# One decoder layer on eight cores: another order of loads, and small work moved between engines

## The diff under test

SyncE's list: the tenth pair of `ada` tiles is loaded ahead of the second `w_qo` tile, and `w_qo` tiles 3 to 7 and the last `w_v` pairs ahead of the twelfth `ada` pair and of the `w_out` quarters. GpSimd's list: the second head's taps are added, and value halves 5 and 6 made, before the wait for `rows_ready`, or in the gaps between heads; VectorE keeps half 7 alone. ScalarE scales the sigmoid gates by `out_norm_m` and squares the attention output straight from PSUM, both formerly VectorE's. VectorE does one `ada_sum` instead of three between the attention norm and its product into `cat`, and the other two behind it. TensorE's `ada_product(4, 8)` is cut in two, and the second half goes behind `values(3)`.

```diff
@@ sync
             ada_load(8)
             wqo_load(0)
             wv_load(0)
+            ada_load(9)
             wqo_load(1)
+            wv_load(1)
             wqo_load(2)
-            wv_load(1)
-            ada_load(9)
             ada_load(10)
-            ada_load(11)
-            wout_load(0)
             wqo_load(3)
             wqo_load(4)
             wv_load(2)
+            wqo_load(5)
+            ada_load(11)
+            wqo_load(6)
+            wout_load(0)
+            wqo_load(7)
+            wv_load(3)
             wout_load(1)
-            wqo_load(5)
-            wqo_load(6)
             wout_load(2)
-            wv_load(3)
-            wqo_load(7)
             wout_load(3)
@@ gpsimd
             conv_keys(0)
+            conv_keys(1)
             value_low(3)
             value_low(4)
+            value_low(5)
             pool.wait_ge(S("rows_ready"), 1)
-            for c in range(1, M_HEADS):
-                conv_keys(c)
+            conv_keys(2)
+            conv_keys(3)
+            value_low(6)
             conv_queries()
@@ scalar
+            conv_taps(1)
             value_high(3)
             value_high(4)
-            conv_taps(1)
             conv_silu(0)
+            value_high(5)
             conv_taps(2)
-            value_high(5)
             conv_silu(1)
@@
                 ins = A(mo[:, c, :], mo_turned(c), ACT.Sigmoid, bias=cols[:, C_MO + c:C_MO + c + 1])
-                ins.then_inc(S("mo_ready"), 1)
+                own.did(ins)
             conv_silu(3)
+            own.settle()
+            for c in range(M_HEADS):
+                A(mo[:, c, :], mo[:, c, :], ACT.Copy, scale=cols[:, C_OUTM + c:C_OUTM + c + 1]).then_inc(S("mo_ready"), 1)
@@
             prob_out(3)
+            act.wait_ge(S("o_dot"), PAIRS)
+            A(att_sq[:, :, :], value_bank[:, 0:PAIRS * A_DH].rearrange("p (a d) -> p a d", a=PAIRS), ACT.Square
+              ).then_inc(S("att_sq"), 1)
             act.wait_ge(S("heads_mean"), 2)
@@ vector
             dve.sem_inc(S("rows_ready"), 1)
-            value_low(5)
             best_keys(1)
-            value_low(6)
-            value_low(7)
...
                             ).then_inc(S("zq_ready"), 1)
+            value_low(7)
             dve.wait_ge(S("wcol"), 3)
@@
             ada_sum(25)
-            dve.wait_ge(S("mo_ready"), M_HEADS)
             four_tiles = [P, 4, OWN]
-            own.do(V.tensor_tensor(mo[:, :, :], mo[:, :, :], cols[:, C_OUTM:C_OUTM + 4].unsqueeze(2).broadcast_to(four_tiles),
-                                   ALU.mult))
-
             ada_sum(26)
@@
+            dve.wait_ge(S("mo_ready"), M_HEADS)
             dve.wait_ge(S("hm_tr"), 1)
             V.tensor_tensor(cat[:, 0:4, :], by_tile(hm_bank), mo[:, :, :], ALU.mult).then_inc(S("cat"), 1)
             ada_sum(27)
-            dve.wait_ge(S("o_dot"), PAIRS)
             heads_o = value_bank[:, 0:PAIRS * A_DH].rearrange("p (a d) -> p a d", a=PAIRS)
-            own.do(V.tensor_copy(att[:, :, :], heads_o))
-            own.do(V.tensor_tensor(att_sq[:, :, :], att[:, :, :], att[:, :, :], ALU.mult))
+            dve.wait_ge(S("att_sq"), 1)
             own.do(V.reduce_sum(o_rs[:, :], att_sq[:, :, :], AX.X))
...
-            V.tensor_tensor(att[:, :, :], att[:, :, :], o_rs[:, :].unsqueeze(2).broadcast_to(three), ALU.mult
+            V.tensor_tensor(att[:, :, :], heads_o, o_rs[:, :].unsqueeze(2).broadcast_to(three), ALU.mult
                             ).then_inc(S("att_ready"), 1)
-            for n in range(21, 24):
-                ada_sum(n)
+            ada_sum(21)
             dve.wait_ge(S("att_tr"), 1)
             V.tensor_tensor(cat[:, 4:8, :], by_tile(att_bank),
                             cols[:, C_OUTA:C_OUTA + 4].unsqueeze(2).broadcast_to(four_tiles), ALU.mult).then_inc(S("cat"), 1)
-            for n in range(28, 32):
+            for n in (22, 23, 28, 29, 30, 31):
                 ada_sum(n)
@@ tensor
-            ada_product(0, 2)
+            ada_product(0, 3)
             logits(2)
-            ada_product(2, 4)
+            ada_product(3, 4)
...
-            ada_product(4, 8)
+            ada_product(4, 6)
             pe.wait_ge(S("hm_ready"), 1)
...
             values(3)
+            ada_product(6, 8)
```

## The program it belongs to

```python
# D = 1024, T = 512, float32
ada = silu(c) @ w_ada + b_ada                 # 6 * D columns: sh1, sc1, g1, sh2, sc2, g2
h = rmsnorm(x, norm1_g) * (1 + sc1) + sh1
z = h @ w_in + b_in                           # mq, mk, mv, mo, mi, mf, aq, ak, av, iq, ik, iw
qk = silu(causal_conv(concat(mq, mk), conv_qk))       # 4 taps
hm = headnorm(mlstm(q, k, mv, mi, mf), out_norm_m) * sigmoid(mo)     # 4 heads of 128
ha = headnorm(sparse_attention(aq, ak, av, top-k by iq, ik, iw), out_norm_a)   # 8 heads of 64
x = x + g1 * (concat(hm, ha) @ w_out)
h2 = rmsnorm(x, norm2_g) * (1 + sc2) + sh2
# PEER: 8 heads choose 16 of 16384 experts for each token
x = x + g2 * sum(gate * gelu(h2 . u_expert) * v_expert)
out = rmsnorm(x, final_g)
```

## Baseline

| what | value |
|---|---|
| time, median of 3 runs | 375.56 us (374.39 to 377.67) |
| the profiled execution's own time | 376.68 us |
| its span (slowest core, 2); the other cores | 374.5 us; 369.6 to 374.3 us |
| mean granted TensorE clock, cores | 0.836 to 0.846 |
| busy: PE, DVE, ACT, POOL | 73%, 65%, 39%, 28% |
| bytes moved by DMA, mean rate | 117.55 MB, 314 GB/s |
| chain that ended last, by engine | DMA 56%, PE 20%, DVE 13%, issue 4%, ACT 3% |
| first expert gather starts | 156.36 us |

### Its profile

How to read it: one execution, slowest core, us unless ns; L and a number is a source line. 1 busy time by engine, 2 the same in 40 slices (tenths; PEclk the granted TensorE clock), 3 DMA queues, 4 the chain that set the end, 5 groups by cost and what they waited for, 6 DMA issues and landing times.

```text
span 374.5 us, 4452 instructions; the slowest of 8 cores (369.6 to 374.5 us)
## 1 busy us (share of the span) xinstructions
PE 272.9 (73%) x1488; PEld 169.1 (45%) x1488; DVE 243.5 (65%) x568; ACT 147.8 (39%) x372; POOL 105.8 (28%) x111
## 2 busy tenths in 40 slices
PE   6799899987998979996446876097662555657554
PEld 2666465666786746884233332063220332223232
DVE  2688896799799788884883446953439734333353
ACT  1732333794776522245252323332322522222233
POOL 2000000272683000176415344055332263340000
PEclk9999999998999999997858589779655585556996
DMA  7999999999999999699999999999999999999980
GB/s 169 314 340 332 337 335 327 340 329 349 294 312 340 318 341 320 245 275 298 336 330 334 332 340 332 340 333 333 326 331 338 336 317 338 328 340 334 325 285 33
DMA packets 18330, 117.55 MB, mean 314 GB/s; under 512 B 2178, under 2 KB 2178, under 8 KB 6530
## 3 DMA queue, kind: packets, MB, share of 16 engines
q0 software_dynamic: 9648, 67.11, 53.9%
q1 hardware_dynamic: 8514, 50.08, 40.9%
q10 hardware_dynamic: 146, 0.07, 0.1%
HBM read 117.00 MB, written 0.26 MB: 313 GB/s over the span
## 4 chain that ended last, share of the span: by engine, by line
DMA 56%; PE 20%; DVE 13%; issue 4%; ACT 3%; POOL 2%; SPq 1%; POOLq 0%; DVEq 0%; ACTq 0%
DMA ring<-in_experts,expert 19%; DMA ring_more<-in_experts,expert 8%; DMA ring<-in_experts,half_row 8%; DMA ada_wide<-in_ada 5%; PE bank L1593 5%; DMA ada_early<-in_ada 5%; DMA wa_raw<-in_w_a 4%; DMA ada_raw<-in_ada 4%; DMA wqo_raw<-in_w_qo 3%; PE bank L1228 2%; POOL ring L542 2%; PE bank L1229 1%; PE bank L1296 1%; PE bank L1230 1%; DVE ada_raw L821 1%
## 5 line engine op out<-in xcount | busy, mean ns | idle before, releaser
L1593 PE MATMUL bank<-ring,diag 128*64 128x256 f32 x352 | 68.1, 530 | 50.0 <-ACT diag L790 47.9
L1196 DVE CUSTOM_DVE_ANT_0 dot_junk<-ring,h_tok 128x1024 f32<-128x1024 f32 x44 | 53.4, 1224 | 59.3 <-DMA ring<-in_experts,expert 56.1
L1593 PEld LDWEIGHTS bank<-ring,diag 128*64 128x64 f32 x352 | 35.9, 187 | 86.3 <-issue 83.1
L542 POOL DMA_INDIRECT ring<-in_experts,expert x41 | 46.1, 1125 | 100.3 <-PE bank L1593 57.3
L1593 PE MATMUL bank<-ring_more,diag 128*64 128x256 f32 x160 | 32.4, 526 | 29.3 <-ACT diag L790 29.3
L786 ACT ACTIVATE gelu<-dots 128x1 f32<-128x1 f32 x64 | 12.9, 201 | 93.7 <-DVE dots L1196 93.5
L1196 DVE CUSTOM_DVE_ANT_0 dot_junk<-ring_more,h_tok 128x1024 f32<-128x1024 f32 x20 | 24.3, 1224 | 29.8 <-DMA ring_more<-in_experts,expert 29.6
L1593 PEld LDWEIGHTS bank<-ring_more,diag 128*64 128x64 f32 x160 | 15.8, 182 | 45.8 <-issue 44.3
L542 POOL DMA_INDIRECT ring_more<-in_experts,expert x20 | 22.2, 1109 | 36.7 <-PE bank L1593 34.9
L500 POOL TENSOR_TENSOR wv_lo<-wv_raw,wv_hi 128x512 fp32r<-128x512 f32 x5 | 7.2, 1452 | 76.1 <-DVE score L922 69.0
L790 ACT ACTIVATE diag<-half_sum,coef 128x64 f32<-128x64 f32 x64 | 22.3, 348 | 13.3 <-PE bank L1593 11.6
(11 more groups left out here) (300 smaller groups left out, 515.6 us busy)
## 6 DMA issues: line engine op xcount, KB each, us to landing
wa_raw<-in_w_a SPq DMA_DIRECT2D x8, 896.0 KB, 14.8
ada_raw<-in_ada SPq DMA_DIRECT2D x6, 1024.0 KB, 17.6
ada_early<-in_ada SPq DMA_DIRECT2D x6, 1024.0 KB, 19.6
wqo_raw<-in_w_qo SPq DMA_DIRECT2D x8, 512.0 KB, 14.3
wout<-in_wout SPq DMA_DIRECT2D x4, 1024.0 KB, 13.3
ada_side<-in_ada SPq DMA_DIRECT2D x4, 1024.0 KB, 16.2
wq<-in_wq SPq DMA_DIRECT2D x4, 1024.0 KB, 17.5
wg<-in_g SPq DMA_DIRECT2D x4, 1024.0 KB
```

What stands on the lines that cost most here:

```text
L542: pool.indirect_dma_start(out=ring_slot(n), out_offset=None, in_=experts, in_offset=bass.IndirectOffsetOnAxis(ap=expert[:, pair, k:k + 1], ...
L1196: V.tensor_tensor_reduce(out=dot_junk[:, n % 2, :], in0=ring_slot(n)[:, 0:D], in1=h2_tok[:, :], scale=1.0, scalar=0.0, op0=ALU.mult, op1=A ...
L1593: ins = mm(y_bank[k][below(half), 0:D // 4], diag[:, n % 2, :], v[:, c], start=(n == 0), stop=(n == SLOTS - 1))
```

## Measured

Run time went up by 1.0%.

The changed kernel takes 379.78 us (379.10 to 380.47), against 375.42 us for the kernel before in the same runs: a ratio of 1.0104, with an interval of 1.0074 to 1.0134. That is 4.4 us slower, outside the range forecast.

The account below looks back on a forecast made before the run. Up to about 150 us the queue of weight loads was taken to bound the kernel, then gathers that start only after routing. Only VectorE's saving was to remain: 375.56 - 0.7 = 374.9 us, range 372.6 to 376.9 us.

Parts of the forecast that it names:

- the wide ada pair would land as before: Ahead of the mLSTM norm: DMA engines full, same bytes ahead in either order, so the last wide pair lands near 129.1 us.
- VectorE decides from there on: From 129.1 us to g1 at 145.56 us, VectorE's own list was claimed to set the time.
- The fourth query tile arrives earlier and TensorE's wait of 3.3 us goes: Ahead of the attention stage: the new load order removes TensorE's wait of 3.3 us for that tile.
- The front of the attention stage comes 3 to 5 us sooner: Start of the attention stage: earlier tile and two value halves off VectorE bring 3 to 5 us, expected to be lost again.
- the 4 to 6 us forecast: VectorE's wait for the last wide ada pair, ahead of the mLSTM norm: 4 to 6 us instead of 1.95.
- sums moved behind the product into `cat` change nothing by themselves: End of attention stage: product comes about 2.5 us sooner, but both sums must still end before g1 at 145.56 us.
- 0.5 to 0.8 us saved by the ScalarE square: Between wide pair and g1: copy and square, 0.42 us each, leave VectorE; less the ScalarE square, 0.5 to 0.8 us remain.
- The case for slower: TensorE, idle from about 126 to 132 us, gets half its clock, costing 2 to 3 us: 378 us; slower's chance 0.06.

## Looking back

### Why the prediction was wrong

I forecast 374.9 us (372.6 to 376.9), no change by more than 1%; measured were 379.78 us, 4.4 us and 1.04% slower. The main cause is the new order of loads: SyncE issues its loads in list order, and the new list puts waits for free query-weight buffers ahead of loads that could already have gone, so the DMA engines run short of work between 66 and 102 us. On two chips where the kernel before takes 370.97 and 370.56 us, the old order put back and all else as changed took 370.37 us, 0.9991 times the kernel before, and the new order alone in the kernel before took 373.62 us, 1.0104 times (1.0046 to 1.0162). The full change measured 1.0104 where the kernel before took 375.42 us. Two steps of the forecast failed: that the wide ada pair would land as before, and that VectorE decides from there on.

- **The fourth query tile arrives earlier and TensorE's wait of 3.3 us goes: right.** On core 2 no TensorE product waits for that tile any more; on four other cores 0.15 to 1.26 us are left.
- **The front of the attention stage comes 3 to 5 us sooner: too high in the mean.** VectorE was ready for the sum over the wide pair at 125.9 us by the mean of the cores, against 127.5 us before: 1.6 us sooner, 3.0 us on core 2, and 2.4 us later on one core. On core 2 TensorE had new waits, of 1.94 and 0.72 us, for low halves made by GpSimd; on three cores the first wide pair was late as well. VectorE then waited 3.0 to 4.4 us for the last wide pair (before: 0 to 2.5 us), at the low end of the 4 to 6 us forecast or below it.
- **"The DMA engines are full there, the same bytes stand ahead of the last wide ada pair in either order, and so that pair still lands near 129.1 us": this is the main step that failed.** The bytes ahead are the same, but a full queue was taken from one window, 114 to 126 us, and carried over to the stretch where the order changed. There the fullness was a result of the old order. By 102 us the mean core had moved 31.58 MB instead of 32.11, and the sum over the wide pair began at 129.51 instead of 128.42 us, on the last core at 132.63 instead of 129.86 (on core 2 at 127.20, sooner than the 129.1 us forecast). In five kernels with new orders of loads, 0.63 to 1.83 MB were missing by 102 us against the kernel with the old order, and this sum began 1.5 to 5.8 us later. A load list with waits in it is not a list of bytes: each wait must be read with what stands behind it.
- **From the wide pair on VectorE decides, so sums moved behind the product into `cat` change nothing by themselves: wrong in the changed kernel, and the second step that failed.** There TensorE decides: its values took 3.52 and its first projection 3.65 us on core 2, instead of 1.90 and 1.95, and VectorE waited 2.74 us for the attention transposes behind them. From the start of the sum over the pair to g1 it was 19.9 us by the mean of the cores instead of 16.7. These 3.2 us are the larger part of the 4.1 us by which the first gather started later. With the old loads and the rest of the change the step holds: the product into `cat` came 9.0 us after the start of that sum, and g1 after 16.3 us, where the kernel before had 11.7 and 16.7 us in the first runs.
- **0.5 to 0.8 us saved by the ScalarE square: not told apart from nothing.** With the old loads it was 26.9 us from that sum to the first gather, by the mean of the cores, against 27.5 us in the kernel before. That is 0.6 us less, but the two were traced in runs whose speed differs by 1.2%, and the time has an interval of 0.9967 to 1.0015 around the kernel before.
- **The case for slower (TensorE idle ahead of the mLSTM norm, half clock for the values and the projection, 2 to 3 us, 378 us), given a chance of 0.06: it happened, and near the size stated.** After an idle 3.18 us on core 2 (3.15 to 6.47 us over the cores) the granted clock of 126 to 138 us was 0.65, a mix of the level of 1.2 GHz with that of 2.4 GHz, and the values took 3.52 instead of 1.90 us. The Trainium skill (TensorE: Matmul & The Clock Gate, What's actually happening) tells of these two levels, the lower for an idle and the upper for a busy TensorE; the rows that nearly double after the idle stretch agree. But it follows from the new loads, and they cost time without it. With the old loads put back TensorE idled 0.2 us there and kept its clock. With the new loads alone seven of eight cores kept it (values 1.90 us), at 1.0104 times the kernel before; with both orders at the end of the stage undone the stretch to g1 was 16.6 us, at 1.0119 times.

What stays open: the changed kernel itself was not timed on the chips of the experiments, so the shares of the late bytes and of TensorE's low clock in the 4.4 us are not settled. Seven filler products kept the clock (values 1.90 us on all cores) and left 1.0087 times the kernel before (1.0056 to 1.0118), but they took 6.28 us themselves on core 1, in the same stretch, so they don't give the price of the clock either. What is settled is that without the new loads nothing of the loss is left, and that the loads alone bring about 1%. No order of loads was found that keeps both the early query tiles and the full queue.

### What to carry to other kernels

Where one engine issues all loads in program order, every wait for a free buffer holds back all loads behind it. Before a tile is moved forward, look at how many bytes are already queued when its wait begins, and keep loads whose buffers come free early between those that wait for slow ones. When three query tiles stood in a row, each behind such a wait, SyncE needed 17.54 us for them, the DMA share fell to 0.47, and the kernel took 1.0255 times the kernel before. Two reads show a queue that has run short: the time from issue to landing (14.3 us before, 6.8 us after the change) and the DMA share in the very stretch. And a load order that moves one wait can open another: here it left TensorE idle ahead of a norm, and its clock fell, so look at what each engine does while the late bytes are awaited.

### What the runs showed of the hardware

The same program took 375.42 us in the first runs and 370.97 and 370.56 us on the two chips of the experiments, 1.2% less, more than the change cost. By 66 us the kernel before had moved 20.52 MB in the first runs, and the six kernels of the experiments 20.91 to 20.99 MB; so only ratios from one chip compare. Late bytes are not shared out evenly either: in the changed kernel the sum over the wide pair began between 127.2 and 132.6 us on the eight cores, in the kernel before between 126.6 and 129.9 us. With two loads moved ahead, four cores had moved 29.9 to 30.2 MB by 102 us and the other four 31.3 to 32.2 MB, one of each in every pair of neighbouring cores (0 and 1, 2 and 3, and so on); why is not shown. With the new loads alone the spread was no larger than before (125.9 to 129.3 us).
